# Eight-expert stage of a decoder step: evictions ahead of the weight splits, output tiles over four PSUM banks, four wide experts instead of five

### What is the reference?

```python
def _swiglu(x, w_gu, w_down, f):
    gu = x @ w_gu
    return (jax.nn.silu(gu[..., :f]) * gu[..., f:]) @ w_down

def _moe_ffn(x, router, w_gu, w_down):
    logits = (x @ router).astype(jnp.float32)
    top_v, top_i = lax.top_k(logits, TOP_K)
    wts = jax.nn.softmax(top_v, axis=-1)
    gate = jnp.sum(jax.nn.one_hot(top_i, N_EXPERTS, dtype=jnp.float32) * wts[..., None], axis=-2)
    y = jnp.zeros_like(x)
    for e in range(N_EXPERTS):
        y = y + gate[..., e:e + 1] * _swiglu(x, w_gu[e], w_down[e], D_FF_EXPERT)
    return y
```

### What does the change do?

WIDE falls from 5 to 4. In a wide expert, ScalarE and VectorE list the eviction of a finished pair of gate/up tiles ahead of the next two splits, one split between the two steps of the eviction and one after them; in the down part they list the eviction of an output tile ahead of the split. Output tiles go round four PSUM banks (d % 4) instead of two, M_half has two buffers there, and output tile d is transposed in the middle of d + 2 instead of d + 1, so two instead of one are left over to the next expert.

```diff
--- before.py
+++ after.py
@@ -28,7 +28,7 @@
 CMAX = max(CAPS)
 BASE = tuple(sum(CAPS[:r]) for r in range(8))
 ROWS = sum(CAPS)
-WIDE = 5
+WIDE = 4
 SPLITS = 4
 TBANK = (5, 6, 7, 0, 1, 2, 3, 5, 6, 7)
 EARLY = 3
@@ -1211,12 +1211,14 @@
                     if j % 2 == 0:
                         ge(pe, m_h, (r - WIDE) * FT + g * 2 + (j // 2 - 1))
                     if r == WIDE and q in (0, 2):
-                        pe.wait_ge(m_yt, KT * r - 1 + q // 2)
+                        pe.wait_ge(m_yt, KT * r - 3 + q // 2)
                     pe.wait_ge(w_in[slot % RAW], 16 * (slot // RAW + 1))
                     for k in range(KT):
                         last = mm(ps[:, j // 2, (j % 2) * c:(j % 2 + 1) * c], raw[:, slot % RAW, k, :], own[:, k, :],
                                   start=(k == 0), stop=(k == KT - 1))
                     last.then_inc(w_used, 1)
+                    if q == 1 and r == WIDE:
+                        turn(r - 1, KT - 2)
                     if q == 3 and r:
                         turn(r - 1, KT - 1)
                 if r + 1 < NE:
@@ -1251,14 +1253,14 @@
                     if j == 0:
                         if r or f >= 2:
                             pe.wait_ge(m_sum, SUM + r * FT + f - 1)
-                    if r and q < 2:
-                        pe.wait_ge(m_yt, KT * r - 1 + q)
+                    if r and q < 4:
+                        pe.wait_ge(m_yt, KT * r - 3 + q)
                     pe.wait_ge(m_wl, WL + base + q + 1)
                     for k in range(KT):
                         last = in_parts(2 * (f % 2) + j, base + q, k, own[:, k], k == 0, k == KT - 1)
                     last.then_inc(w_used, 1)
-                    if q == 3 and r:
-                        turn(r - 1, KT - 1)
+                    if q in (1, 5) and r:
+                        turn(r - 1, KT - 2 + q // 4)
                 if r + 1 < NE:
                     expert_rows(r + 1)
                 for q in range(KT * FT):
@@ -1268,15 +1270,17 @@
                         pe.wait_ge(m_wl, WL + rel + 1)
                     if q == 0:
                         pe.wait_ge(m_sum, SUM + r * FT + FT - 1)
-                    elif f == 0 and d >= 2:
-                        pe.wait_ge(m_yt, r * KT + (d - 1))
+                    elif f == 0 and d == 2:
+                        pe.wait_ge(m_sum, SUM + r * FT + FT)
+                    elif f == 0 and d >= 4:
+                        pe.wait_ge(m_yt, r * KT + (d - 3))
                     if d == 0:
                         pe.wait_ge(m_hp, HP0 + 2 * (r * FT + f + 1))
-                    last = in_parts(d % 2, rel, k, hid[:, f], f == 0, f == FT - 1)
+                    last = in_parts(d % 4, rel, k, hid[:, f], f == 0, f == FT - 1)
                     if k == KT - 1:
                         last.then_inc(w_used, 1)
-                    if f == FT // 2 and d:
-                        turn(r, d - 1)
+                    if f == FT // 2 and d >= 2:
+                        turn(r, d - 2)
 
             pe.wait_ge(r_dve, COUNTED)
             over = pe.value_load(R_over[0:1, 0:1], min_val=0, max_val=1)
@@ -1808,28 +1812,33 @@
             def wide_expert(r):
                 c, e12, base = CAPS[r], r * FT, r * 36
                 own = hidden_of(r)
-                for n in range(24):
-                    high_weights(base + n + SPLITS)
-                    if n % 2 == 0:
-                        continue
-                    f = n // 2
+                for f in range(FT):
+                    n = 2 * f + 1
                     act.wait_ge(w_used, S_MOE + base + n + 1)
+                    if r and f == 0:
+                        act.wait_ge(m_yt, KT * r)
                     s(A(M_half[:, :, 0:c], ps[:, 2 * (f % 2):2 * (f % 2) + 2, c:2 * c], ACT.Copy), m_half, HALF + r * PER + f + 1)
+                    if f < FT - 1:
+                        high_weights(base + n - 1 + SPLITS)
                     act.wait_ge(m_sum, SUM + e12 + f + 1)
                     s(A(M_s[:, f % 2, 0:c], M_sum[:, 0, 0:c], ACT.Silu), m_silu, e12 + f + 1)
+                    if f < FT - 1:
+                        high_weights(base + n + SPLITS)
                 f = FT - 1
                 act.wait_ge(m_hf, HF + e12 + f + 1)
                 act.wait_ge(m_hp, HP0 + 2 * (e12 + f))
                 s(A(own[:, f, 0, :], M_hf[:, f % 2, 0:c], ACT.Copy), m_hp, HP0 + 2 * (e12 + f) + 1)
+                high_weights(base + 22 + SPLITS)
+                high_weights(base + 23 + SPLITS)
                 if r + 1 < NE:
                     expert_rows(r + 1)
                 d = 0
                 for n in range(24, 36):
-                    high_weights(base + n + SPLITS)
                     if d < KT and n + 1 == 24 + ((d + 1) * FT + KT - 1) // KT:
                         act.wait_ge(w_used, S_MOE + base + n + 1)
-                        s(A(M_half[:, 0, 0:c], ps[:, d % 2, c:2 * c], ACT.Copy), m_half, HALF + r * PER + FT + d + 1)
+                        s(A(M_half[:, d % 2, 0:c], ps[:, d % 4, c:2 * c], ACT.Copy), m_half, HALF + r * PER + FT + d + 1)
                         d += 1
+                    high_weights(base + n + SPLITS)
 
             act.wait_ge(r_dve, COUNTED)
             over = act.value_load(R_over[0:1, 0:1], min_val=0, max_val=1)
@@ -2412,6 +2421,8 @@
                 for f in range(FT):
                     dve.wait_ge(m_silu, e12 + f + 1)
                     s(V.tensor_tensor(own[:, f, :], M_s[:, f % 2, 0:c], ps[:, f % 2, c:2 * c], MUL), m_h, e12 - WIDE * FT + f + 1)
+                    if f == 0 and r == WIDE:
+                        turned(r - 1, KT - 2)
                     if f == 1 and r:
                         turned(r - 1, KT - 1)
                 for d in range(KT - 1):
@@ -2437,39 +2448,42 @@
             def wide_expert(r):
                 c, e12, base = CAPS[r], r * FT, r * 36
                 own = hidden_of(r)
-                for n in range(24):
-                    low_weights(base + n + SPLITS)
-                    if n % 2 == 0:
-                        continue
-                    f = n // 2
+                for f in range(FT):
+                    n = 2 * f + 1
                     dve.wait_ge(m_half, HALF + r * PER + f + 1)
                     if f:
                         dve.wait_ge(m_silu, e12 + f)
                     s(V.tensor_tensor(M_sum[:, :, 0:c], ps[:, 2 * (f % 2):2 * (f % 2) + 2, 0:c], M_half[:, :, 0:c], ADD), m_sum, SUM + e12 + f + 1)
+                    if f < FT - 1:
+                        low_weights(base + n - 1 + SPLITS)
                     dve.wait_ge(m_silu, e12 + f + 1)
                     if f >= 2:
                         dve.wait_ge(m_hp, HP0 + 2 * (e12 + f - 1))
                     s(V.tensor_tensor(M_hf[:, f % 2, 0:c], M_s[:, f % 2, 0:c], M_sum[:, 1, 0:c], MUL), m_hf, HF + e12 + f + 1)
-                    if f == 1 and r:
-                        turned(r - 1, KT - 1)
+                    if f in (0, 2) and r:
+                        turned(r - 1, KT - 2 + f // 2)
+                    if f < FT - 1:
+                        low_weights(base + n + SPLITS)
                 f = FT - 1
                 dve.wait_ge(m_hp, HP0 + 2 * (e12 + f) + 1)
                 s(V.tensor_tensor(own[:, f, 1, :], M_hf[:, f % 2, 0:c], own[:, f, 0, :].bitcast(F), SUB), m_hp, HP0 + 2 * (e12 + f + 1))
+                low_weights(base + 22 + SPLITS)
+                low_weights(base + 23 + SPLITS)
                 if r + 1 < NE:
                     low_rows(r + 1)
                 d = 0
                 for n in range(24, 36):
-                    low_weights(base + n + SPLITS)
                     if d < KT and n + 1 == 24 + ((d + 1) * FT + KT - 1) // KT:
-                        if d:
-                            turned(r, d - 1)
                         dve.wait_ge(m_half, HALF + r * PER + FT + d + 1)
                         if d >= 2:
                             dve.wait_ge(m_tr, r * KT + d - 1)
                         elif r:
                             dve.wait_ge(m_tr, (r - 1) * KT + KT - 1 + d)
-                        s(V.tensor_tensor(M_yt[:, d % 2, 0:c], ps[:, d % 2, 0:c], M_half[:, 0, 0:c], ADD), m_yt, r * KT + d + 1)
+                        s(V.tensor_tensor(M_yt[:, d % 2, 0:c], ps[:, d % 4, 0:c], M_half[:, d % 2, 0:c], ADD), m_yt, r * KT + d + 1)
+                        if d >= 2:
+                            turned(r, d - 2)
                         d += 1
+                    low_weights(base + n + SPLITS)
 
             over = dve.value_load(R_over[0:1, 0:1], min_val=0, max_val=1)
             with dve.If(over > 0):
```

### What does the profiler show before the change?

One profiled execution on the slowest core, in us unless ns is written; L12 is line 12 of the kernel. 1 busy time (PEld: TensorE's weight loads), 2 busy tenths in 40 slices (PEclk: granted clock), 3 DMA queues, 4 the chain that ended last, 5 costly groups with the idle time before them and its releaser, 6 DMA issues.

```text
span 2652.8 us, 44020 instructions
## 1 busy us (share of the span) xinstructions
PE 2326.2 (88%) x17174; PEld 2192.2 (83%) x17174; DVE 1186.3 (45%) x1790; ACT 764.2 (29%) x1267; POOL 1035.6 (39%) x1507
## 2 busy tenths in 40 slices
PE   8998889899999988999997788784988878789993
PEld 8988859899999978888886688583877878779993
DVE  3674323311011377777776452242645656551104
ACT  2351321210011144333332212322535545441103
POOL 4656616688888765333330067052100101000001
PEclk9999899899999989999998899985999988889996
DMA  7224441222222222121211034405545646557884
GB/s 286 96 64 153 157 177 64 89 87 88 88 87 87 80 85 65 59 67 59 59 59 43 27 106 180 175 17 195 191 169 178 210 152 231 172 182 243 288 275 162
DMA packets 98660, 348.17 MB, mean 131 GB/s; under 512 B 13504, under 2 KB 18752, under 8 KB 93616
## 3 DMA queue, kind: packets, MB, share of 16 engines
q1 hardware_dynamic: 73136, 279.08, 31.4%
q10 hardware_dynamic: 19328, 45.18, 4.9%
q0 software_dynamic: 6016, 21.43, 2.3%
HBM read 319.19 MB, written 26.47 MB: 130 GB/s over the span
## 4 chain that ended last, share of the span: by engine, by line
PE 51%; DVE 17%; issue 15%; ACT 7%; POOL 6%; DMA 3%; ACTq 0%; DVEq 0%; POOLq 0%; SPq 0%
PE ps L621 25%; DVE moe_wl L2425 6%; PE ps L1217 4%; PE ps L861 4%; ACT moe_wh L1806 4%; PE ps L1242 3%; POOL wl L527 3%; PE ps L1232 2%; DMA raw<-weights 2%; POOL wh L523 2%; PE ps L722 1%; PE ps L1244 1%; DVE x L1922 1%; PE ps L1072 1%; PE ps L1068 1%
## 5 line engine op out<-in xcount | busy, mean ns | idle before, releaser
L523 POOL TENSOR_TENSOR wh<-raw,tab 128x256 fp32r<-128x256 f32 x672 | 440.2, 685 | 807.5 <-PE ps L621 542.1
L527 POOL TENSOR_TENSOR wl<-raw,wh 128x256 fp32r<-128x256 f32 x672 | 519.6, 804 | 0.0
L621 PE MATMUL ps<-xh,wh 128*128 128x272 f32 x2048 | 306.2, 300 | 48.7 <-POOL wl L527 16.2
L621 PEld LDWEIGHTS ps<-xh,wh 128*128 128x128 f32 x2048 | 276.9, 195 | 63.4 <-issue 26.3
L2425 DVE TENSOR_TENSOR moe_wl<-raw,moe_wh 128x1024 fp32r<-128x1024 f32 x180 | 224.4, 1247 | 200.8 <-ACT moe_wh L1806 198.9
L621 PE MATMUL ps<-xh,wl 128*128 128x272 f32 x2048 | 297.9, 296 | 0.0
L1242 PE MATMUL ps<-moe_x,moe_wh 128*128 128x416 f32 (+4 forms) x960 | 275.1, 364 | 18.0 <-DVE work L2448 10.7
L621 PE MATMUL ps<-xl,wh 128*128 128x272 f32 x2048 | 280.9, 289 | 0.0
L621 PEld LDWEIGHTS ps<-xh,wl 128*128 128x128 f32 x2048 | 276.3, 194 | 1.8 <-issue 0.5
L621 PEld LDWEIGHTS ps<-xl,wh 128*128 128x128 f32 x2048 | 266.1, 189 | 0.0
L1806 ACT ACTIVATE moe_wh<-raw 128x1024 fp32r<-128x1024 f32 x180 | 190.8, 1060 | 184.3 <-PE ps L1244 160.8
(11 more groups left out here) (403 smaller groups left out, 3792.9 us busy)
## 6 DMA issues: line engine op xcount, KB each, us to landing
raw<-weights SPq DMA_DIRECT2D x488, 512.0 KB, 3.9
moe_h<-cache SPq DMA_DIRECT2D x6, 2048.0 KB, 9.5
moe_h<-cache ACTq DMA_DIRECT2D x4, 2048.0 KB, 14.8
work<-cache SPq DMA_DIRECT2D x4, 2048.0 KB, 8.6
moe_h<-rows_x POOLq DMA_DIRECT2D x14, 512.0 KB, 7.6
rows_x<-lnsq ACTq DMA_DIRECT2D x9, 512.0 KB, 10.9
work<-scratch ACTq DMA_DIRECT2D x16, 272.0 KB, 4.2
work<-cache ACTq DMA_DIRECT2D x2, 2048.0 KB, 10.9
```

The lines of the kernel that those rows point to most:

```text
L523: nc.gpsimd.tensor_tensor(flat(h1[:, k0:k1]), flat(r1[:, k0:k1]), one_col, MUL).then_inc(pool_hi, 1)
L527: low = nc.gpsimd.tensor_tensor(flat(l1[:, k0:k1]), flat(r1[:, k0:k1]), flat(h1[:, k0:k1]).bitcast(F), SUB)
L621: last = mm(ps[:, 2 * i + h, 0:HT], w[:, par_, k, :], a[:, k, h * HT:(h + 1) * HT], start=(n == 0 and k == 0), stop=(n == 2 and k == KT - 1))
```

### What were the times without the change?

| | before |
|---|---|
| time, median of 3 (lowest to highest) | 2650.15 us (2644.76 to 2653.52) |
| profiled execution: its time; its span | 2654.72 us; 2652.8 us |
| mean granted TensorE clock | 0.937 of full speed |
| TensorE (PE) matmuls busy | 2326.2 us, 88% of the span |
| VectorE (DVE) busy | 1186.3 us, 45% |
| ScalarE (ACT) busy | 764.2 us, 29% |
| GpSimd (POOL) busy | 1035.6 us, 39% |
| moe_wl splits on DVE (L2425), 180 of 128x1024 | 224.4 us, mean 1247 ns |
| moe_wh splits on ACT (L1806), 180 of 128x1024 | 190.8 us, mean 1060 ns |

### Faster or slower?

Run time went down by 5.0%.

The kernel after takes 2517.49 us (median of four executions, 2510.14 to 2525.48) where the kernel before takes 2651.84 us (2644.76 to 2654.55): a ratio of 0.9498, with a 95% interval of 0.9463 to 0.9533.

What follows compares the result with a forecast made beforehand. The prediction took TensorE to set the pace of the expert stage, unsteadily because of waits in the down part. It summed 70 + 12 + 22 = 104 us less, so 2546 us, range 2520 to 2580.

Steps and rivals of the forecast that it cites:

- the down part: Wide experts' output tiles: without `turn`'s waits, 36 or 33 us where 53 was, 17 to 18 less each, 70 for four.
- the gate/up order: Wide experts' gate/up: reordering can return at most TensorE's idle 2.8 us (rank 0) and 4.5 us (rank 2), some 12 over four.
- The 7 us for transposes: Down part of a wide expert: 7 us added for transposes to the 29 or 26 us of eight output tiles.
- the stretch of 53 us: Rank 0's down part before the change: 53 us long with 39.8 us busy, granted clock 0.84.
- The clock: Wide experts' down part: waits also cost clock, 0.84 granted in rank 0 against 1.00 in its gate/up part.
- Demotion: Rank 4 becomes narrow: an estimated 97 us as wide, 75 us with 144 columns as narrow, 22 us less.
- Splits late: Splits queued behind evictions starve TensorE: 1 us on each of 144 wide tiles plus lower clock, near 2690 us; slower 0.03.

### Why was the prediction right in direction and too small?

Two terms of the forecast's sum were too small: the down part, put at 70 us and measured at 92, and the gate/up order, put at 12 us and measured at 19 in gate/up itself and at 26 with the hand-over to the down part.

**The main cause.** Output tiles no longer make TensorE wait for their eviction. Before, the transpose of an output tile stood half a tile behind its end, while the eviction stood behind a split of 1.06 us on ScalarE and one of 1.23 us on VectorE: 60.6 us of waits over five wide experts, and half the clock for 92.2 us of the stage. With four banks and the transpose one tile later as the only changes the kernel took 2552.7 us against 2647.4, which is 94.7 of the 134 us. Listing the gate/up evictions ahead of the splits adds about 30 us (with that order alone put back, 2547.6 us against 2517.5). What lies between those two runs, four wide experts and the evictions first in the down part, is 5 us, 2552.7 to 2547.6, which the intervals of the two runs do not separate. Alone these two are worth more, the demotion of the fifth expert about 25 us (2622.8 us) and the down order 80 us (2566.9 us), but the down order cures the same wait as the later transpose, so the single gains do not add up.

**Down part: mechanism right, size wrong.** The prediction put 36 us where it read 53 us for rank 0, 17 to 18 us less per wide expert, 70 us for four. Measured from the last gate/up sum to the next expert's first, ranks 0 to 3 fell from 227.3 to 135.3 us, 92 us or 23 each; some 5 us of that came from the gate/up order (with it put back alone the part took 140.7 us). Two readings made most of the rest of the difference. The 7 us for transposes, for which the prediction named no row, fits 32 of them at the 0.21 us spacing of transposes ahead of the stage, where the clock was half; at full clock they start 0.11 us apart, so the 32 of an expert take 3.5 us. TensorE's timeline in the kernel after, one output tile of rank 0 from transpose to transpose (start, length, what):

```profile
1909.45 0.27 PE L1200 MATMUL ps<-tab,moe_h 128*128 128x128 f32 x1
1909.56 0.27 PE L1202 MATMUL ps<-tab,moe_h 128*128 128x128 f32 x1
1909.58 0.44 PE L1244 MATMUL ps<-moe_hs,moe_wh 128*128 128x416 f32 x1
...
1913.28 0.27 PE L1200 MATMUL ps<-tab,moe_h 128*128 128x128 f32 x1
```

An output tile takes 3.83 us: twelve pairs at 0.30 us, as the prediction had priced them, and 0.23 us for transposes. The other reading was the stretch of 53 us, cut by eye: from sum to sum the part was 60.3 us, of which about 5 are the next expert's first step, so 55 us stood to be shortened and not 53.

**The clock.** The prediction said that the waits also cost clock, and took full clock for the dense part; that was right. With matmuls that nobody reads put into those waits of the kernel before, the granted clock in rank 0's output tiles was 1.00, half clock fell to 10.2 us, and the kernel took 2631.8 us against 2647.4 though TensorE did more. So 15.5 us of the cost was clock, by this test (12 to 23 by the interval), and the rest the waits. The Trainium skill, on the page "TensorE: Matmul & The Clock Gate", section "A second HAM failure mode: psum-queue depth-cycling", tells of a kernel whose short idle gaps between groups of matmuls, as it cycles through PSUM banks, make the clock swing between its two levels; this case's trace agrees, with 20 pieces of half clock between 1855 and 2400 us before and none in the kernel after, where the gaps were gone. The Trainium skill, in the section "Terms" of that page, prices such time as the throttled time times the share of speed lost; as an estimate from the 82 us of half clock that those matmuls took away, that is 41 us, where the run measured 15.5. The trace of the kernel before shows where the difference can lie. By the order of its matmuls, TensorE was idle for only 7.6 of the 92.2 us, but for about 25 us it worked between the start of an output tile and the transposes in its middle, which wait for the eviction of the tile before: a faster TensorE reaches that wait sooner and waits longer. About 42 us lie between the transposes and the end of a tile, where a faster TensorE does bring the next eviction forward.

**Gate/up: the step that failed as a bound.** The prediction took TensorE's recorded idle time, 2.8 us in rank 0 and 4.5 us in rank 2, as the most that the order could give back, and put 12 us for four experts. Gate/up fell by 19.3 us in the traces, and with its order alone put back it took 219.9 us instead of 198.9. A step of two tiles became 0.16 us shorter in rank 0 (4.96 to 4.80) and 0.51 us in rank 3 (4.64 to 4.13), where TensorE in most steps now runs its sixteen pairs without a gap. The stretches that were read end behind the last gate/up sum, so not all of their idle time was that of gate/up. Rank 2 of the kernel before from its first to its last sum (length; busy PE, PEld, DVE, ACT, POOL; PEclk, DMA share, GB/s):

```profile
2082.07:2134.73 52.66, 50.22 (x373) 48.83 (x372) 37.10 (x46) 32.12 (x44) 11.03 (x26) 1.00 0.74 246
```

These are 2.4 us of recorded gaps, and 5.1 us were gained; rank 0 has none between the same marks (55.85 us, all of them busy), and 3.1 us were gained. The ends of matmuls are modelled, so recorded gaps are no sure upper bound. The Trainium skill says of TensorE's end times that they are estimated, on the page "Perfetto Trace Analysis", section "Tensor Engine Instruction (MATMUL, LD_WEIGHTS)"; no run here shows by how much.

The prediction also gave the hand-over to the down part no term: TensorE waited 2 us per wide expert for the last hidden tile, 9.9 us over five in the kernel before and 7.6 us over four with the old order put back, and not at all in the kernel after, where the last two splits are listed behind that tile. The row of the kernel before (total us, times, longest):

```profile
PE ps L1242 <- DVE moe_hs L2457: 9.9, 5, 2.3
```

In all the order was worth 26 us in the wide experts, and 12 were forecast.

**Demotion: right.** 97 us for rank 4 as a wide expert and 75 us as a narrow one were forecast; 98.0 and 75.9 us were measured. Much of those 22 us would have come without the demotion, though: with four banks and the later transpose alone the fifth expert took 81.6 us as a wide one, and the gate/up order gave the wide experts another 5 to 9 us each. An estimate from these is 73 to 77 us for a wide fifth expert in the kernel after, against 75.9 us as a narrow one. No run has the kernel after with five wide experts, so it is not shown that the demotion still gains anything there.

**Splits late: it did not happen.** The forecast's way to the other side was splits that come late behind the evictions. In the kernel after TensorE waits 2.1 us in all for moe_wl, in four places, and the gate/up step is the dense pace of its sixteen pairs (4.80 us at 0.30 us each in rank 0).

The sum was 70 + 12 + 22 = 104 us; by parts it is 92 + 19 + 22 = 133 us, against 134 us by the medians.

### What carries over to other kernels?

A consumer that stands half a tile behind its producer in one engine's list waits for everything listed ahead of the eviction on the engines between; one more tile of distance, paid with PSUM banks, hid the eviction here in either order (at most 3.4 us of waits were left), and reordering the lists is a second cure for the same wait, with little to gain behind the first. Price what becomes dense at full clock from rows taken at full clock, and take the old time from event to event over the whole part. Recorded idle time of TensorE within one part is not the most that a tighter schedule gives back; compare the step with its dense pace, and look at the hand-overs too. Ask of each gain whether it is left once the others are in.

### What did the runs show of the hardware that was not expected?

In the kernel before, TensorE's waits of mostly 1.3 to 3.1 us, one every 6 to 7 us, went with its lower clock, 1.2 GHz, again and again: 92.2 us in 20 pieces. In rank 0's down part the clock fell at or right behind each of the four waits of 2.5 to 3.0 us and at neither of the two of 1.3 us. With matmuls that nobody reads put into the same waits, half clock fell to 10.2 us and the kernel's time by 15.5 us. After the change the clock stayed at the upper level, 2.4 GHz, without a break for 621 us, from 1843.5 to 2464.7 us of the span.
